# Dilated attention's cached K and V: each tile of 128 rows fetched as two transfers of 64 rows, to the even and to the odd partitions

## The chip, the core and the metric

The kernel runs on one core of one Trainium2 chip. The metric is the device time of one execution in microseconds. Three runs of the kernel before took 2652.87, 2647.1 and 2661.28 us; the median, 2652.87 us, is the time that the change is measured against.

## The reference

Two decoder layers are computed for a prompt of 512 positions and for a sample group of 8 sequences with 8 new positions each. The first layer is a recurrent mixer beside forgetting attention over paged caches ("fox" in the kernel), the second is dilated attention, and each is followed by an MLP. The change touches only the second layer's attention of the sample group over its past: 16 heads of 64, and a window buffer of 2048 rows of 1024 numbers (4 KB) for K and as many for V, for each of the 8 sequences.

```python
DIL_PAIRS = ((128, 1), (512, 4), (2048, 16))
def _dilated_gather(q, k_all, v_all, q_idx, d, span):
    idx = q_idx[:, None] - d * jnp.arange(span + 1)[None, :]
    ...
    s = jnp.einsum('nqhd,nqkhd->nqhk', q, kg).astype(f32) * ATTN_SCALE
    ...
    o = jnp.einsum('nqhk,nqkhd->nqhd', pr, vg.astype(f32)) / den[..., None]
    return m, den, o
...
        k_all = jnp.concatenate([past_k.astype(k.dtype), k], axis=1)
        v_all = jnp.concatenate([past_v.astype(v.dtype), v], axis=1)
        q_idx = past_k.shape[1] + jnp.arange(T)
        stats = [_dilated_gather(q, k_all, v_all, q_idx, d, w // d) for w, d in DIL_PAIRS]
    y = _mix_branches(stats).reshape(B, T, D_C).astype(h.dtype) @ w_out
```

The three branches are mixed by their softmax denominators, so a key that two branches see counts twice. The last 512 past rows are read whole by the first two branches. Of the 1536 rows ahead of them only the third branch reads any: every sixteenth row counted back from each of the 8 queries, which is rows 0 to 7 of every group of 16.

## The kernel before, in words

All work is written out by hand in blocks, one program for each engine, which wait on semaphores for one another. The blocks in order are: inputs and conditioning, the fox layer (prompt, then its past, `attend_past` called from `fox`), the recurrent mixer, the first MLP, the dilated layer (`dilated`, L2515 to L2639), its output projection, the second MLP and the stores.

**Tiles of the past.** A sequence's K comes as 10 tiles of 128 rows, 512 KB each, one row to a partition. Tiles 0 to 5, called early here, take 16 groups each, from each group its rows 0 to 7: sixteen runs of eight rows (32 KB) whose starts lie 64 KB apart. Tiles 6 to 9, called late here, take 128 rows that lie in one run. V comes in the same way. `load_tile` (L2527) makes the two loaders; each tile is one transfer (L2538) that adds 16 to a semaphore. `dilated_keys` (L138) says which past row lies in which tile and partition; the table `lc_past` (L117), the logarithm of how many branches see a key, is built from it, and it is the only place where the order of rows within a tile matters.

**The order of the work.** `attend_past` (L1181) runs over the 80 K tiles, 10 for each of 8 sequences, in half tiles of 512 columns, which it calls turns: 160 of them. For a turn TensorE transposes four 128x128 blocks (L1281), ScalarE makes their fp16 upper part (L1363), VectorE the lower part (L1383), and TensorE multiplies both by the queries (L1292 to L1294), two turns behind. Scores go to a softmax over the sequence (L1392 to L1430, with one maximum across partitions on GpSimd, L1267), and 20 turns behind the transposes TensorE multiplies by V (L1323).

**The queues.** K has four buffers (the tile `vTd`), V has eight (`vslot`). SyncE issues K: for tile t it waits until the transposes of tile t - 4 are done, then issues (L1254 to L1256). GpSimd issues V: for tile t it waits until TensorE has used up tile t - 8 (L1240 to L1249), and on the same queue it takes the maximum across partitions once in ten tiles. The first four K tiles are issued earlier, while the prompt's attention of this layer still runs (`first_reads`, L2542). Two of the last V tiles are issued by SyncE into K buffers.

**How a consumer knows a tile is there.** It waits for a multiple of `LANDED` (K) or `V_LANDED` (V) on the buffer's semaphore; both default to 16 (L1181, used in L1225 to L1238 and L1277).

**The fox layer's past** goes through the same `attend_past`. Its K tile is two pages of 128 rows of 2 KB; each page is one transfer of 256 KB into every other partition, two rows (4 KB) to a partition:

```python
eng.dma_start(dst[a:P:2, :], src[ds(page, 1), :, :].rearrange("a (p e) n -> (a p) (e n)", e=2)).then_inc(done, 16)
```

That is L1515, called with `LANDED=32`. Fox's V comes mostly by indirect transfers from GpSimd (L1525), of 128 partitions each.

Of the kernel before, what the change touches and what calls it, by code (L numbers as in the profile page):

```python
# [13 lines left out]
P = 128  # L14
# [4 lines left out]
NDEC = NSEQ * NNEW  # L19
# [29 lines left out]
def shape_constants():  # L49
# [62 lines left out]
    dist = (3 * P + i)[:, None] - far  # L112
    odd["lc_prompt"] = log_count(dist, dist >= 0)
    keys = dilated_keys()
    q = np.arange(NNEW)
    dist = (WIN + q)[None, None, :] - keys.T[:, :, None]
# [20 lines left out]

def dilated_keys():  # L138

    early = (np.arange(96)[:, None] * 16 + np.arange(8)[None, :]).reshape(6, P)  # L140
    return np.concatenate([early, 1536 + np.arange(512).reshape(4, P)])

class Steps:
# [17 lines left out]
def build_trunk(nc, I, O):  # L162
# [6 lines left out]
    def sem(name):  # L169
        count[0] += 1  # L170
        live.append(nc.alloc_semaphore(name=f"{name}_{count[0]}"))
        return live[-1]
# [2342 lines left out]
    def dilated():  # L2515
        with ExitStack() as outer:
            odd_consts = sb(outer, "odd_consts", [P, width(at_od)])
            R = {k: odd_consts[:, o:o + n] for k, (o, n) in at_od.items()}
# [4 lines left out]
            K_home = [flat(vT)[:, i * 1024:(i + 1) * 1024] for i in range(4)]  # L2523
            k_in = [sem(f"k_in{i}") for i in range(4)]
            oc_in = sem("oc_in")

            def load_tile(name):  # L2527

                src = I[name][0].rearrange("b w h d -> b w (h d)")
                early = src.rearrange("b (g r) n -> b g r n", r=16)  # L2530

                def load(eng, n, dst, done):
                    seq, tile = divmod(n, DILT)
                    if tile < 6:
                        a = early[seq:seq + 1, tile * 16:(tile + 1) * 16, 0:8, :].rearrange("a g r n -> (a g) r n")
                    else:
                        a = src[seq:seq + 1, 1536 + (tile - 6) * P:1536 + (tile - 5) * P, :].rearrange("a w n -> (a w) n")
                    eng.dma_start(dst[:, :], a).then_inc(done, 16)  # L2538
                return load
            load_k, load_v = load_tile("state_dil_k"), load_tile("state_dil_v")  # L2540

# [7 lines left out]
            with ExitStack() as sc:  # L2549
# [70 lines left out]
                def stores(sp, a_out, d_out):  # L2620
# [15 lines left out]

            attend_past(DILT, 2, 2, 4, 8, 0, 0, (QB, QH, QL), KNEW, VNEW, load_k, load_v,
                        lambda s, t0, n: R["lc_past"].rearrange("p (t q) -> p t q", t=DILT)[:, t0:t0 + n, :].unsqueeze(2).to_broadcast([P, n, 16, 8]),
                        lambda s: R["lc_new"][0:NDEC, 8 * s:8 * s + 8].unsqueeze(1).to_broadcast([NDEC, 16, 8]), K_home, k_in)  # L2639

    def add_and_store():
# [42 lines left out]
    with top:  # L2685
        with ExitStack() as even:
            decay = sb(even, "decay", [P, NSEQ, 8, PAGES])
            recycling(load_and_turn)(decay)
            recycling(fox)(decay)
        recycling(rwkv)()  # L2690
        recycling(mlp)(UP0, DOWN0, 1)
        recycling(dilated)()
        recycling(project_mixed)(ODOUT, 2)
        recycling(mlp)(UP1, DOWN1, 3)
        recycling(add_and_store)()
# [34 lines left out]
```

## Time and profile before

| | |
|---|---|
| median of three runs | 2652.87 us |
| span of the profiled execution, first to last instruction | 2628.4 us |
| median less that span (launch and end, outside of the trace) | 24.5 us |
| TensorE (PE) busy, share of the span | 2264.2 us, 86% |
| VectorE (DVE) busy | 1440.4 us, 55% |
| ScalarE (ACT) busy | 872.6 us, 33% |
| GpSimd (POOL) busy | 342.1 us, 13% |
| bytes moved by transfers | 392.62 MB, 149 GB/s over the span |

The profile gives the span of the execution that it shows and no other time for it. PE is TensorE's multiplications, PEld its weight loads, SP is SyncE, whose queue issues transfers. A line such as L1281 is a line of the kernel. The page cuts the span into 40 slices of 65.7 us. "DMA share" is the mean busy share of the core's 16 DMA engines; it can come out a little over 1 in a short stretch, since a packet counts where it starts. The dilated layer's past, from its first transpose to the last, lies between 1810 and 2102 us, and its last products end a little before 2118 us.

### The profile page before, as it was taken

What the parts mean: (1) busy time and instruction counts of PE and PEld (TensorE: products, weight loads), DVE (VectorE), ACT (ScalarE), POOL (GpSimd) and SP (SyncE); (2) the same over time, 40 slices, a digit from 0 to 9 for tenths busy, and PEclk for the clock granted to TensorE, in tenths of its full rate; (3) what the DMA queues carried; (4) which work ended last, traced back from release to release, by engine and by line L of the source; (5) the groups of instructions that cost most, each with busy time, mean ns of one, the idle gap of its engine ahead of it and who ended that gap; (6) DMA issues with size and microseconds to landing.
All of it is one profiled execution on the core that took longest, in us unless ns stands there. A gap on an engine that the chain in (4) does not pass through costs nothing. (4 is left out here: it accounts for less than half of the span.)

```text
span 2628.4 us, 63413 instructions
## 1 busy us (share of the span) xinstructions
PE 2264.2 (86%) x26373; PEld 1765.9 (67%) x26373; DVE 1440.4 (55%) x2317; ACT 872.6 (33%) x1577; POOL 342.1 (13%) x434
## 2 busy tenths in 40 slices
PE   6788888888978987799999989997777776999998
PEld 3566777776737864577777757655666654777776
DVE  2436788885565546654422365476666657453223
ACT  2335444442231222333312221165333323333222
POOL 2003233331000000111100000033111110111000
PEclk8898899998978987899999989998878888999999
DMA  7323899995250034123233224444999921332331
GB/s 251 107 81 124 282 380 381 375 379 189 74 192 19 4 105 132 56 73 89 80 97 89 88 79 138 145 129 111 267 288 278 277 82 39 91 88 81 89 89 61
DMA packets 306664, 392.62 MB, mean 149 GB/s; under 512 B 23680, under 2 KB 224714, under 8 KB 306404
## 3 DMA queue, kind: packets, MB, share of 16 engines
q1 hardware_dynamic: 276580, 282.15, 35.0%
q0 software_dynamic: 29824, 106.71, 12.4%
q8 instruction: 198, 3.24, 0.5%
q14 instruction: 62, 0.51, 0.1%
HBM read 378.11 MB, written 10.70 MB: 148 GB/s over the span
## 5 line engine op out<-in xcount | busy, mean ns | idle before, releaser
L836 PE MATMUL bank<-yT,WH 128*128 128x288 f16 x3200 | 533.0, 290 | 45.9 <-DVE yT L690 34.6
L836 PEld LDWEIGHTS bank<-yT,WH 128*128 128x128 f16 x3200 | 314.2, 99 | 144.8 <-issue 48.8
L900 DVE SCALAR_TENSOR_TENSOR WL<-wring,WH 128x1024 f16<-128x1024 f32 x194 | 255.1, 1319 | 258.4 <-ACT WH L880 258.3
L1383 DVE TENSOR_TENSOR KL<-bank,KH 128x512 f16<-128x512 f32 x416 | 281.0, 687 | 174.5 <-ACT KH L1363 166.2
L1363 ACT CAST KH<-bank 128x512 f16<-128x512 f32 x416 | 242.3, 584 | 360.5 <-PE bank L1281 358.5
L836 PE MATMUL bank<-uT,WH 128*128 128x288 f16 x2048 | 338.2, 288 | 10.6 <-DVE WL L900 10.6
L836 PE MATMUL bank<-yT,WL 128*128 128x288 f16 x1600 | 331.8, 290 | 0.0
L880 ACT ACTIVATE WH<-wring 128x1024 f16<-128x1024 f32 x194 | 203.5, 1054 | 266.2 <-PE bank L836 221.4
L836 PEld LDWEIGHTS bank<-uT,WH 128*128 128x128 f16 x2048 | 201.6, 99 | 63.4 <-DVE WL L900 11.2
L836 PE MATMUL bank<-uT,WL 128*128 128x288 f16 x1024 | 210.9, 288 | 0.0
L836 PE MATMUL bank<-hT,WH 128*128 128x288 f16 x960 | 164.0, 295 | 29.1 <-DVE hT L727 18.7
L836 PEld LDWEIGHTS bank<-yT,WL 128*128 128x128 f16 x1600 | 158.4, 99 | 42.0
L1281 PE MATMUL bank<-cst,vTd 128*128 128x128 f32 x640 | 125.9, 330 | 50.1 <-DMA vTd<-in_state_dil_k 48.1
L1323 PE MATMUL bank<-vslot,ST 128*16 128x128 f32 x2720 | 111.4, 315 | 27.3 <-ACT ST L1368 25.2
L836 PEld LDWEIGHTS bank<-hT,WH 128*128 128x128 f16 x960 | 96.1, 101 | 57.0 <-DVE WL L900 30.2
L1281 PEld LDWEIGHTS bank<-cst,vTd 128*128 128x128 f32 x640 | 82.5, 165 | 61.9 <-DMA vTd<-in_state_dil_k 54.7
L1292 PE MATMUL bank<-QH,KH 128*128 128x16 f16 x1024 | 104.2, 172 | 23.0 <-DVE KL L1383 22.5
L836 PEld LDWEIGHTS bank<-uT,WL 128*128 128x128 f16 x1024 | 100.8, 98 | 26.2
L1525 POOL DMA_INDIRECT vslot<-in_cache_fox_v,vrow_of x91 | 93.9, 1032 | 148.9 <-PE bank L1323 127.0
L957 DVE TENSOR_SCALAR rd<-bank 128x288 f32<-128x288 f32 x64 | 29.2, 457 | 148.7 <-PE bank L836 148.7
L1292 PEld LDWEIGHTS bank<-QH,KH 128*128 128x128 f16 x1024 | 88.3, 98 | 32.9 <-DVE KL L1383 30.1
L954 POOL TENSOR_TENSOR uT<-qa,uT 128x288 f32 x64 | 54.5, 852 | 406.4 <-ACT uT L948 406.4
(457 smaller groups left out, 3967.9 us busy)
## 6 DMA issues: line engine op xcount, KB each, us to landing
wring<-in_ada_w SPq DMA_DIRECT2D x96, 512.0 KB, 4.6
vTd<-in_state_dil_k SPq DMA_DIRECT2D x80, 512.0 KB, 12.7
vslot<-in_state_dil_v POOLq DMA_DIRECT2D x78, 512.0 KB, 12.8
yT<-in_cache_fox_k SPq DMA_DIRECT2D x128, 256.0 KB
krows<-in_cache_fox_k SPq DMA_DIRECT2D x128, 256.0 KB
wring<-in_mlp_up SPq DMA_DIRECT2D x64, 512.0 KB, 4.1
wring<-in_mlp_down SPq DMA_DIRECT2D x64, 512.0 KB, 3.9
wring<-in_ev_w_in SPq DMA_DIRECT2D x26, 512.0 KB, 3.8
```

The source lines that it names most:

```text
L836: last = nc.tensor.matmul(bank[b + h][:, 0:HALF], w[s % 2][:, c, :], x[:, s % parts * KC + c, h * HALF:(h + 1) * HALF], start=(s % parts = ...
L880: nc.scalar.mul(WH[s % 2][:, :, :], w[:, :, :], WSCALE).then_inc(high_ok, 1)
L900: nc.vector.scalar_tensor_tensor(WL[s % 2][:, :, :], w[:, :, :], WSCALE, WH[s % 2][:, :, :], ALU.mult, ALU.subtract).then_inc(w_free, 1)
L954: nc.gpsimd.tensor_tensor(chunk_at(rest, oc, 0, HALF), qa[:, :], chunk_at(high, oc, 0, HALF), ALU.subtract).then_inc(rest_a, 1)
L957: nc.vector.tensor_scalar(rd[:, :], ps[:, 0:HALF], 0.0, 0.5 / WSCALE, ALU.max, ALU.mult).then_inc(relu_d, 1)
L1281: last = nc.tensor.transpose(b[:, j * P:(j + 1) * P], K[t % KR][:, 512 * part + j * P:512 * part + (j + 1) * P], ident)
L1292: nc.tensor.matmul(o, KH[i][:, jc], QH[:, v, j, :], start=True, stop=False)
L1323: last = nc.tensor.matmul(o[32 * j:32 * j + 16, 256 * e:256 * e + P], st[:, u, 16 * j:16 * j + 16], rows[:, 512 * part + j * P:512 * part ...
L1363: nc.scalar.copy(KH[i][:, :], turned[n % NT][:, :]).then_inc(hi_out, 1)
L1383: nc.vector.tensor_tensor(KL[i][:, :], turned[n % NT][:, :], KH[i][:, :], ALU.subtract).then_inc(lo_out, 1)
L1525: nc.gpsimd.indirect_dma_start(dst[:, :], None, v_rows, bass.IndirectOffsetOnAxis(ap=vrow_of[:, n:n + 1], axis=0), bounds_check=320 * PAGE ...
```

## The change

Each tile is issued as two transfers of 64 rows: the first goes to partitions 0, 2, 4, ... 126, the second to 1, 3, 5, ... 127. Of an early tile the first transfer takes rows 0 to 3 of each group, the second rows 4 to 7. Of a late tile the first takes its first 64 rows, the second the other 64. Each transfer adds 16, so a consumer waits for multiples of 32. `dilated_keys` is reordered to match. It holds for K and V, on SyncE's and GpSimd's queues alike. No other instruction is added, removed or moved.

```diff
 def dilated_keys():
-    early = (np.arange(96)[:, None] * 16 + np.arange(8)[None, :]).reshape(6, P)
-    return np.concatenate([early, 1536 + np.arange(512).reshape(4, P)])
+    early = (np.arange(96)[:, None] * 16 + np.arange(8)[None, :]).reshape(6, 16, 2, 4).transpose(0, 1, 3, 2).reshape(6, P)
+    late = 1536 + np.arange(512).reshape(4, 2, 64).transpose(0, 2, 1).reshape(4, P)
+    return np.concatenate([early, late])
...
                 def load(eng, n, dst, done):
                     seq, tile = divmod(n, DILT)
-                    if tile < 6:
-                        a = early[seq:seq + 1, tile * 16:(tile + 1) * 16, 0:8, :].rearrange("a g r n -> (a g) r n")
-                    else:
-                        a = src[seq:seq + 1, 1536 + (tile - 6) * P:1536 + (tile - 5) * P, :].rearrange("a w n -> (a w) n")
-                    eng.dma_start(dst[:, :], a).then_inc(done, 16)
+                    for half in range(2):
+                        if tile < 6:
+                            a = early[seq:seq + 1, tile * 16:(tile + 1) * 16, 4 * half:4 * half + 4, :].rearrange("a g r n -> (a g) r n")
+                        else:
+                            first = 1536 + (tile - 6) * P + 64 * half
+                            a = src[seq:seq + 1, first:first + 64, :].rearrange("a w n -> (a w) n")
+                        eng.dma_start(dst[half:P:2, :], a).then_inc(done, 16)
...
-                        lambda s: R["lc_new"][0:NDEC, 8 * s:8 * s + 8].unsqueeze(1).to_broadcast([NDEC, 16, 8]), K_home, k_in)
+                        lambda s: R["lc_new"][0:NDEC, 8 * s:8 * s + 8].unsqueeze(1).to_broadcast([NDEC, 16, 8]), K_home, k_in, LANDED=32, V_LANDED=32)
```

## Rows read from the trace of the kernel before

**Rows 1.** The page: span, granted clock, DMA share and rate in 40 slices.

```profile
span 2628.4 us, 63413 instructions
...
PEclk8898899998978987899999989998878888999999
DMA  7323899995250034123233224444999921332331
GB/s 251 107 81 124 282 380 381 375 379 189 74 192 19 4 105 132 56 73 89 80 97 89 88 79 138 145 129 111 267 288 278 277 82 39 91 88 81 89 89 61
```

**Rows 2.** Waits from 1803 to 2125 us: total us, times, longest us.

```profile
PEld bank L1281 <- DMA vTd<-in_state_dil_k: 54.7, 39, 4.1
PE bank L1281 <- DMA vTd<-in_state_dil_k: 48.1, 35, 4.0
...
PE bank L1323 <- ACT ST L1368: 25.2, 8, 3.7
```

**Rows 3.** Busy time by stretch: dilated past, fox past, the low-clock start.

```profile
core 0: us, PE busy (x) PEld busy (x) DVE busy (x) ACT busy (x) POOL busy (x), PEclk, DMA share, GB/s
1812.00:2112.00 300.00, 223.73 (x4048) 197.39 (x4052) 189.28 (x331) 104.89 (x183) 45.16 (x85) 0.79 1.00 274
...
290.00:590.00 300.00, 253.21 (x5249) 223.73 (x5250) 240.76 (x389) 139.39 (x241) 112.52 (x113) 0.94 0.99 373
...
1826.00:1836.00 10.00, 7.30 (x84) 6.81 (x84) 3.27 (x6) 2.92 (x5) 0.00 (x0) 0.50 1.03 283
```

**Rows 4.** The page's DMA issues: count, KB each, median us to landing.

```profile
vTd<-in_state_dil_k SPq DMA_DIRECT2D x80, 512.0 KB, 12.7
vslot<-in_state_dil_v POOLq DMA_DIRECT2D x78, 512.0 KB, 12.8
yT<-in_cache_fox_k SPq DMA_DIRECT2D x128, 256.0 KB
```

**Rows 5.** Four stretches of the dilated past: two mixed, two with late tiles.

```profile
1945.00:1960.00 15.00, 12.06 (x240) 10.80 (x238) 9.12 (x19) 4.96 (x9) 2.09 (x4) 0.84 1.03 281
...
1955.00:1966.00 11.00, 7.72 (x128) 6.66 (x125) 7.30 (x17) 3.70 (x8) 2.18 (x4) 0.69 1.03 273
...
1896.20:1898.40 2.20, 2.20 (x49) 2.10 (x48) 1.27 (x2) 1.60 (x3) 0.98 (x2) 1.00 1.03 413
...
1932.40:1934.40 2.00, 2.00 (x47) 1.88 (x46) 1.62 (x4) 1.32 (x3) 1.00 (x2) 1.00 1.02 406
```

**Rows 6.** DMA issues from 1727 to 1896.4 us: the two streams' counts.

```profile
vTd<-in_state_dil_k SPq DMA_DIRECT2D x28, 512.0 KB, 11.5
vslot<-in_state_dil_v POOLq DMA_DIRECT2D x21, 512.0 KB, 10.8
```

**Rows 7.** SyncE's queue: two input loads at the program's start, the first K tiles.

```profile
1.92 0.43 SPq L404 DMA_DIRECT2D xrow<-in_x_prompt  x1
2.39 0.57 SPq L405 DMA_DIRECT2D xrow<-in_x_sample  x1
...
L2538 SPq DMA_DIRECT2D vTd<-in_state_dil_k x4: 913/1367/2160, 1727.2 to 1731.0; - x4
```

**Rows 8.** The stretches in which those three loads are what moves.

```profile
6.00:10.50 4.50, 0.45 (x5) 0.35 (x4) 0.23 (x1) 0.00 (x0) 0.91 (x1) 1.00 1.02 414
11.10:12.10 1.00, 0.00 (x0) 0.00 (x0) 0.00 (x0) 0.00 (x0) 0.99 (x2) 1.00 0.98 195
...
1735.50:1740.50 5.00, 3.65 (x15) 2.16 (x14) 1.98 (x7) 4.63 (x16) 1.94 (x4) 0.66 1.04 261
```

**Rows 9.** Issue durations (ns min/median/max) of both streams, and SyncE's waits in the stage.

```profile
L2538 SPq DMA_DIRECT2D vTd<-in_state_dil_k x80: 327/536/2160, 1727.2 to 2087.8; - x80
...
L2538 POOL DMA_DIRECT2D vslot<-in_state_dil_v x78: 515/530/737, 1810.9 to 2109.1; - x78
...
SPq L2538 <- PE bank L1281: 248.7, 78, 7.4
...
POOL vslot L2538 <- PE bank L1323: 178.3, 35, 9.5
```

**Rows 10.** Durations of the transposes, ns min/median/max.

```profile
L1281 PE MATMUL bank<-cst,vTd x640: 272/273/477, 1810.5 to 2101.8; 128*128 128x128 f32 x160
```

## Prediction

> **What bounds the kernel now.** I read the page's 40 slices first [rows 1]. The transfers keep the 16 engines nine tenths busy or more in two places, slices 6 to 9 (the fox layer's past) and 28 to 31 (the dilated layer's past), but at different rates: 375 to 381 GB/s in the first, 278 to 288 in the second. So in the dilated past the transfers are full without being fast. Then the waits [rows 2]: TensorE's transposes waited 48.1 us for K to land, in 35 waits, which is the largest wait of that engine there; next are 25.2 us for the exponentials, a wait of the sequence's end that no transfer ends. Then the stage as one stretch [rows 3]: in the 300 us from 1812 to 2112 TensorE is busy for 223.7, the DMA share is 1.00 and 274 GB/s arrive. The stage therefore ends when its bytes have arrived: 76 K tiles (80 less the four fetched ahead) and 80 V tiles, 156 tiles of 524 KB, are 81.8 MB, and at 274 GB/s that is 298 us.
>
> Why is it slow? Three comparisons. (a) Both pasts are built of 4 KB pieces, fox's K in transfers of 256 KB to every other partition, the dilated K and V in 512 KB to 128 partitions [rows 4]; the fox stretch runs at 373 GB/s at a share of 0.99 [rows 3], though its transfers are the smaller ones. So size is not it. (b) Within the dilated past the rate is not even. Up to 1896.4 us 28 K and 21 V tiles had been issued [rows 6], of which some four of each are still on their way, since a tile lands 11 to 12 us after its issue and K has only four buffers: K is at tile 6 of its third sequence, the first late one, and V at tile 9 of its second, a late one too. In these 2.2 us 413 GB/s arrive, and ten tiles of each stream later, at 1932.4 us, 406; in the stretches between, where at least one stream brings early tiles, 273 to 281 [rows 5]. (c) The first four K tiles, all early, are fetched while nothing else is moved, and they too get only 261 [rows 7, 8]. So the slowness belongs to early tiles, not to two queues being mixed, and a late tile beside an early one is held back with it.
>
> An early and a late tile differ only in their source: sixteen runs of eight rows, or one run. That can act in two ways: by where the rows are read, 64 KB apart, or by how the rows are then dealt out to the 16 engines, and so by which partitions are written at one moment. The start of the program speaks for the second [rows 7, 8]: the prompt's input, 128 partitions, arrives at 414 GB/s; the sample's input behind it, one run of 256 KB to 64 neighbouring partitions, at 195, with the engines as busy (0.98). A source of one run, and yet half the rate: which partitions are written together is worth a factor of two here. And fox's transfer, one run of the same 256 KB to 64 partitions that lie two apart, shares in 373 GB/s [rows 3].
>
> The Trainium skill ("SBUF — State Buffer", Door 1) says why that could be: four neighbouring partitions share a write port, and partitions 0 to 63 reach only 8 of the 16. The trace agrees in the factor (195 against 414).
>
> **The change part by part.** 
>
> What an early tile costs then is not in the trace, so I bound it. Nothing gained: the rate stays at 261 to 281 [rows 5, 8], mean 271, or 1.93 us a tile. All gained: fox's 373 [rows 3], 1.41 us a tile. Fox's row is nearest in its destinations, but its source is one run; the present rows are nearest in their source. I take the middle, 1.67 us, a saving of 0.26 us a tile.
>
> - Early tiles in the stage: 44 of K (48 less four) and 48 of V, 92. 92 x 0.26 = 24 us.
> - Late tiles, 64: a late one alone keeps its rate (its transfers become what fox's are: one run of 256 KB to every other partition). The eight stretches like that at 1896.4 us hold about 8 x 2.2 us at some 0.4 MB a us, 7 MB or 13 tiles; the other 51 move beside early ones and gain half as much a tile, 51 x 0.13 = 6.6 us.
> - Together 30.6 us of transfer time. TensorE waited 48.1 us for K [rows 2], so all of it can be collected; what is late next are the exponentials (25.2 us), which stay.
> - More issues: SyncE 76 more in the stage at 0.54 us, 41 us, on a queue that waits 248.7 us for transposes there; GpSimd 78 more at 0.53 us, 41 us, beside 178.3 us of waiting for TensorE [rows 9]. Behind GpSimd's issues stands the maximum across partitions, at most 0.53 us later. A tile's second half is issued half a microsecond after the first; three more tiles are in the queue before it and landing takes 12.7 us [rows 4], so that is covered. If the cover went (transfers no longer the bound), SyncE's 0.54 us would show in each K tile, up to 41 us. I cost it at 0.5 us, at the first tile.
> - Twice as many completions: no row prices one. Fox's past has 64 rows per transfer for its K and still gives 373 GB/s [rows 3], which bounds it at little; 0 is taken.
> - TensorE's clock: the mean in the stage is 0.79, in fox's past 0.94, and from 1826 to 1836 us, where TensorE worked 7.3 of 10 us, it is 0.50, that is 1.2 GHz [rows 3]. At that level a transpose takes up to 477 ns for 273 [rows 10]. Shorter waits could give some of this back; none is counted, and it sets the far end of the range.
> - `dilated_keys` changes a table that is built before the launch: nothing.
>
> Sum: 2628.4 - 30.6 + 0.5 = 2598.3 us of span; the median of the runs lies 24.5 us above the span before (2652.87 less 2628.4), so **2622 us**. The profile gives no other time for its own execution, so I carry that distance over.
>
> A rule of the Trainium skill speaks against the change: "DMA: Bandwidth & Descriptors", Rules for kernel authors, says of two transfers to disjoint partition halves not to bother, since both use the same 16 engines, and to use one of 128 partitions. By it the sum would be 0 and the time 2653. The trace agrees that both halves use the same engines (share 1.00) but shows that full engines may move 261 or 414 GB/s, so it does not settle this.
>
> **The rivals.**
>
> 1. *All of it.* Early tiles reach fox's rate. The 81.8 MB would need 219 us, less than TensorE's work and its other waits, 300 - 48 = 252 us; the transposes' wait of 48.1 us goes and TensorE is the bound: 2605 us, and some 10 us less if the clock comes back, 2595. For it: fox's identical destinations at 373. Against: the sixteen groups remain, and an engine still moves between two neighbourhoods. 0.15.
> 2. *Nothing.* The read side sets the rate. The sixteen runs still start 64 KB apart and the rows of a group are still read in the same order, 0 to 3 and then 4 to 7, so nothing changes on that side: 2653 us, 5 either way for the doubled completions. Or crowding is a matter of chance between engines, equally likely with short bursts. For it: the only named difference of late tiles is their source, and no row separates source and dealing out. Against: the sample's input, one run, at 195. 0.24.
> 3. *Slower.* A transfer of 64 rows gives each engine four rows instead of eight; if these are dealt out so that two engines write the same neighbourhood for all of the transfer, as I read the sample's input, the stage falls towards 195 GB/s, late tiles included. Midway between the isolated early tiles (261) and that (195), 228 GB/s, the 81.8 MB take 359 us instead of 298: +61, 2714 us. It decides as soon as the stage's rate falls under 274. For it: V comes from GpSimd's queue, where the trace has no direct transfer of this shape. Against: fox's K. 0.11.
>
> That the change doesn't do what it says can be left aside: the issues double by the code alone.
>
> **How the numbers follow.** The forecast, early tiles partly relieved (2605 to 2640 us), gets 0.50; with the three rivals that makes 1.00. About 0.5%, or 13 us, is what a measurement of this kernel can tell from no change, so faster means under 2639.6 us and slower over 2666. Faster: 0.50 less 0.01 that falls short of the mark, and 0.15, so 0.64. Same: 0.24 and that 0.01, 0.25. Slower: 0.11. The range has to hold the forecast, all of rival 1 but its far tail, and rival 2: 2595 to 2659 us leaves out rival 3 and the tails, about 0.17. The likeliest sign's own range is 2595 to 2640.
>
> **What would show it.** In the profile after: the stage's rate above 274 GB/s, near 305, at a DMA share still near 1; the isolated four K tiles above 261, which is the cleanest sign of all, since nothing else moves there; 413 still reached where late tiles meet; the wait of the transposes for K down from 48.1 to about 18 us; 160 and about 156 issues of 256 KB; fox's past unchanged at 373. An isolated rate that stays at 261 makes the picture of the partitions wrong and rival 2 right. An isolated rate that rises while the stage's does not would mean that mixing the two streams, not the tile, sets the pace. A rate under 261 is rival 3.

## The result and the profile after

The changed kernel takes 2638.91 us (median of 20 runs, 2617.45 to 2645.94), the kernel before, on the same chips, 2651.46 us (20 runs). The ratio is 0.9946 with a 95% interval of 0.9930 to 0.9962: some 14 us faster, 10 to 19. The medians differ by 12.6 us. It went the way that was forecast, but by less than half: from 2652.87 to 2622, some 31 us, had been predicted.

The page's slices, to be read beside [rows 1]:

```profile
span 2634.1 us, 63573 instructions
...
PEclk8899899998977977899999989999888888999999
DMA  7423899996350015123323324452999931332331
GB/s 245 113 77 126 301 358 361 357 352 237 89 193 18 4 43 186 49 73 88 91 78 97 89 71 137 137 160 68 283 286 287 285 92 34 94 88 80 89 89 60
```

The span shown is longer than before (2634.1 against 2628.4 us) though the runs are shorter, because the profile before caught an unusually short one. The fox layer, which the change does not touch, moves 373 GB/s in its stretch there [rows 3]; the profiles of this kernel and of the ten below have 349 to 363. Here it is 358, and the dilated past starts 15.7 us later. In the profile after, the run takes 2635.9 us for a span of 2634.1, so what lies outside of a trace is 1.8 us. With as much, the execution profiled before took about 2630 us, less than any of the twenty runs that were timed (2637.96 and more): so most of the 24.5 us that the table before calls launch and end is not that. The forecast took the 24.5 off and put it back, so it cancels there. I compare the stage alone. Its waits (total us, times, longest), beside [rows 2]:

```profile
PEld bank L1282 <- DMA vTd<-in_state_dil_k: 49.2, 35, 3.6
PE bank L1282 <- DMA vTd<-in_state_dil_k: 43.3, 30, 3.5
...
PE bank L1324 <- ACT ST L1369: 22.5, 8, 3.7
```

The lines of the kernel have moved by one to three. The largest wait is still that for K, 43.3 us where it was 48.1. Then stretches, beside [rows 3, 5, 8]: the K tiles fetched alone, the stage, fox, and two stretches in which late tiles of both streams meet (the columns are those of [rows 3]), and last the kernel before in a stretch of the stage:

```profile
1751.00:1756.00 5.00, 3.65 (x16) 1.98 (x12) 2.16 (x7) 4.71 (x16) 2.17 (x4) 0.68 1.04 269
1828.00:2108.00 280.00, 210.81 (x3889) 186.64 (x3890) 182.05 (x315) 101.94 (x177) 80.67 (x157) 0.82 1.01 285
290.00:590.00 300.00, 245.47 (x5060) 214.04 (x5058) 230.41 (x381) 131.58 (x234) 108.61 (x110) 0.95 0.97 358
1907.00:1909.00 2.00, 2.00 (x44) 1.86 (x43) 1.66 (x3) 1.38 (x4) 1.31 (x3) 1.00 1.04 416
1942.20:1944.40 2.20, 2.20 (x45) 1.96 (x37) 1.37 (x3) 1.17 (x2) 1.66 (x4) 1.00 1.04 413
...
1812.00:2100.00 288.00, 216.09 (x3884) 190.70 (x3884) 181.20 (x314) 102.07 (x178) 43.47 (x82) 0.79 1.01 276
```

Late tiles keep their 413 to 416 GB/s. Early tiles alone get 269 where 261 stood in [rows 8]; the engines are as full as ever. Most of what the prediction looked for moved the way it said, but little: the stage 285 GB/s where 305 was looked for, the wait for K 43.3 us where some 18 were, and the main quantity, the early tile's rate, has hardly moved. The transposes and the issues, beside [rows 9, 10]:

```profile
L1282 PE MATMUL bank<-cst,vTd x640: 272/273/477, 1826.2 to 2109.0; 128*128 128x128 f32 x160
...
L2541 SPq DMA_DIRECT2D vTd<-in_state_dil_k x160: 471/595/2625, 1743.0 to 2096.2; - x160
...
L2541 POOL DMA_DIRECT2D vslot<-in_state_dil_v x156: 500/527/727, 1826.7 to 2116.4; - x156
...
SPq L2541 <- PE bank L1282: 177.5, 75, 6.7
```

From the first transpose to the last it is 282.8 us where it was 291.3 (1810.5 to 2101.8 in [rows 10]); a kernel below that takes as long as the one before has 284.5, so one profile each does not measure the gain. SyncE's queue still waits 177.5 us for transposes, so the doubled issues are covered.

### The profile page after: what moved, and what is told of

Its sections match the earlier page's. It is cut to its first block and busy times, and to the rows that moved or that the text cites. A ratio compares the mean times of both kernels' runs of the same rounds, so it can differ in the third digit from the quotient of the medians.

```text
span 2634.1 us, 63573 instructions
## 1 busy us (share of the span) xinstructions
PE 2263.2 (86%) x26373; PEld 1761.8 (67%) x26373; DVE 1437.3 (55%) x2317; ACT 868.8 (33%) x1577; POOL 380.8 (14%) x512
## 5 line engine op out<-in xcount | busy, mean ns | idle before, releaser
L1282 PE MATMUL bank<-cst,vTd 128*128 128x128 f32 x640 | 123.2, 325 | 45.8 <-DMA vTd<-in_state_dil_k 43.3
```

The lines of the kernel that those rows point to most:

```text
L1282: last = nc.tensor.transpose(b[:, j * P:(j + 1) * P], K[t % KR][:, 512 * part + j * P:512 * part + (j + 1) * P], ident)
```

## The experiments

Theory D says that an early tile is slow because of how its rows are dealt out to the engines, so that the engines crowd some partitions. Theory R says that it is slow because its runs lie 64 KB apart in memory. No view shows which engine writes which partition, so the dealing itself is inferred from rates. In each pair of rows below, the first is the stretch in which the first four K tiles are fetched alone, the second the stage; columns as in [rows 3]. The stage's rate in a single profile scatters by some 3% (the first run below has 284 where the kernel before has 276, at the same time). A stretch of tiles alone, moved by half a microsecond, gives up to 12 GB/s more or less (the change's 269 becomes 281 or 262). So verdicts rest on the ratios and on larger differences of rate. The code cuts show the loader; the table of keys and the number that a consumer waits for follow in each kernel where they have to.

**Runs 36 KB apart.** The first experiment leaves the dealing and changes the distance.

```diff
-                        a = early[seq:seq + 1, tile * 16:(tile + 1) * 16, 0:8, :].rearrange("a g r n -> (a g) r n")
+                        nines = src[:, 144 * tile:144 * tile + 144, :].rearrange("b (g r) n -> b g r n", r=9)
+                        a = nines[seq:seq + 1, :, 0:8, :].rearrange("a g r n -> (a g) r n")
```

> The kernel before with one change: an early tile's sixteen runs of eight rows start 36 KB apart instead of 64 KB (rows 0 to 7 of groups of nine, so the attention reads other past rows than the reference does). Transfers, partitions and the way rows are dealt to engines stay as before. Theory D (dealing: which partitions are written together sets an early tile's rate): nothing changes, the four K tiles fetched alone stay at 261 GB/s (255 to 270), the stage at 270 to 280, the time within 0.5% of before. Theory R (reading: runs 64 KB apart in memory are what is slow): the four tiles rise to 380 to 414 GB/s, the stage ends earlier by 30 to 48 us, the time is 1.2% to 1.8% under before.

```profile
1757.00:1762.00 5.00, 3.71 (x14) 2.23 (x14) 1.96 (x7) 4.47 (x15) 1.77 (x4) 0.66 1.03 247
1834.00:2116.00 282.00, 213.78 (x3902) 190.86 (x3900) 181.91 (x314) 102.69 (x178) 42.96 (x81) 0.79 1.01 284
```

Ratio 1.0005 (0.9988 to 1.0023), and 247 GB/s alone, under the 255 to 270 expected: nothing gained. The distance of 64 KB is not the cause.

**Rows 64 KB apart, dealt in one step.** The opposite: the distance stays and becomes the distance of every single row, but the source is one regular step.

```diff
-    early = (np.arange(96)[:, None] * 16 + np.arange(8)[None, :]).reshape(6, P)
-    return np.concatenate([early, 1536 + np.arange(512).reshape(4, P)])
+    spaced = np.arange(P)[None, :] * 16 + np.arange(8)[:, None]
+    rest = (1536 + np.arange(32)[:, None] * 16 + np.arange(8, 16)[None, :]).reshape(2, P)
+    return np.concatenate([spaced, rest])
...
-                    if tile < 6:
-                        a = early[seq:seq + 1, tile * 16:(tile + 1) * 16, 0:8, :].rearrange("a g r n -> (a g) r n")
+                    if tile < 8:
+                        a = early[seq:seq + 1, :, tile, :].rearrange("a g n -> (a g) n")
                     else:
-                        a = src[seq:seq + 1, 1536 + (tile - 6) * P:1536 + (tile - 5) * P, :].rearrange("a w n -> (a w) n")
+                        g = 96 + 16 * (tile - 8)
+                        a = early[seq:seq + 1, g:g + 16, 8:16, :].rearrange("a g r n -> (a g) r n")
```

> Same bytes and rows as the kernel before, one transfer of 128 partitions per tile, other tiles: tiles 0 to 7 take one row of each of 128 groups (128 rows, each 64 KB after the last, a source of one regular step), tiles 8 and 9 take rows 8 to 15 of sixteen groups each (runs of eight rows 64 KB apart, as an early tile of before). Theory D: a source of one step is dealt like a late tile, so the four K tiles fetched alone reach 380 to 414 GB/s though every row lies 64 KB from the next; eight of ten tiles are fast, the stage is TensorE's, 30 to 55 us shorter, ratio 0.980 to 0.989. Theory R: single rows 64 KB apart are as slow as runs 64 KB apart or slower, 261 GB/s or less alone, and the time is before's or longer, ratio 1.00 to 1.02.

```profile
1745.00:1748.50 3.50, 2.33 (x17) 1.25 (x14) 2.07 (x6) 3.50 (x13) 2.05 (x4) 1.00 0.96 378
1822.00:2082.00 260.00, 205.63 (x3896) 182.73 (x3895) 179.80 (x314) 102.33 (x177) 42.09 (x78) 0.83 0.94 307
```

Ratio 0.9861 (0.9834 to 0.9889), 378 GB/s alone. The rows are the same, each farther from the next than before, and they arrive nearly half as fast again. Theory R falls. Theory D stands, but this pair alone changes the shape of the source and does not show the partitions at work; the lower and upper halves below do.

**The change's two halves.** First the early tiles alone are split (the cut shows it against the changed kernel), then the late ones alone; a consumer waits for 32 where a tile comes in two transfers and for 16 where it comes in one.

```diff
-                    for half in range(2):
-                        if tile < 6:
+                    if tile < 6:
+                        for half in range(2):
                             a = early[seq:seq + 1, tile * 16:(tile + 1) * 16, 4 * half:4 * half + 4, :].rearrange("a g r n -> (a g) r n")
...
+                            eng.dma_start(dst[half:P:2, :], a).then_inc(done, 16)
+                    else:
+                        a = src[seq:seq + 1, 1536 + (tile - 6) * P:1536 + (tile - 5) * P, :].rearrange("a w n -> (a w) n")
+                        eng.dma_start(dst[:, :], a).then_inc(done, 16)
```

> Only the change's early tiles: two transfers of 64 rows for tiles 0 to 5, one of 128 for tiles 6 to 9. If the gain of 0.54% comes from the early tiles' shorter bursts (theory D with little smoothing: isolated tiles 269 GB/s for 261), this has nearly all of it: ratio 0.993 to 0.997. If it comes from finer turns between the two queues or from late tiles, it has half or less: 0.997 to 1.00.

> Only the change's late tiles: two transfers of 64 rows for tiles 6 to 9, one of 128 for tiles 0 to 5. Theory D: a late tile has no bursts to shorten, so nothing, ratio 0.998 to 1.002; late tiles alone keep 400 GB/s and more. If smaller transfers by themselves mix the two queues better, about 0.4 of the change's gain: 0.996 to 0.999.

Early tiles alone, then late tiles alone (the stretch of the first four K tiles of each):

```profile
1753.00:1758.00 5.00, 3.65 (x16) 1.99 (x12) 2.22 (x7) 4.71 (x15) 2.23 (x4) 0.69 1.04 267
...
1750.50:1755.50 5.00, 4.05 (x16) 2.37 (x18) 2.33 (x7) 4.34 (x16) 1.42 (x3) 0.66 1.03 251
```

Early: 0.9963 (0.9939 to 0.9987). Late: 1.0018 (1.0000 to 1.0036). The gain is the early tiles'; splitting the late ones gains nothing, and its interval leaves room for a cost of up to 0.36%. The transposes' wait for K says the same: 48.1, 48.0 and 47.9 us in three kernels whose early tiles come whole (before, runs 36 KB apart, late tiles split), 43.3 and 40.7 in the two in which they come in halves.

**Lower and upper half.** The same 64 rows, to partitions 0 to 63 and 64 to 127. The third and fourth rows are stretches in which both streams bring late tiles, the fastest of this kernel and the slowest full one of the change (a tile is 128 packets of 4 KB, so counting each queue's packets tells where a stream is).

```diff
-                        eng.dma_start(dst[half:P:2, :], a).then_inc(done, 16)
+                        eng.dma_start(dst[64 * half:64 * half + 64, :], a).then_inc(done, 16)
```

 Theory D: the four K tiles fetched alone fall to the sample input's 195 GB/s (180 to 215); the stage, mixed from two queues that may be in different halves, falls to 200 to 250 GB/s, 30 to 110 us longer, ratio 1.011 to 1.042. If partitions did not matter and the change's gain came from smaller transfers: 269 GB/s and 0.9946 as with the change.

```profile
1755.50:1760.50 5.00, 3.34 (x18) 1.73 (x18) 3.42 (x10) 4.93 (x18) 2.13 (x4) 1.00 1.03 254
1832.00:2150.00 318.00, 228.71 (x3930) 202.10 (x3932) 184.10 (x315) 103.23 (x178) 78.84 (x155) 0.74 1.02 252
...
1964.40:1969.30 4.90, 2.94 (x37) 2.73 (x36) 3.98 (x6) 1.51 (x3) 0.00 (x0) 0.53 1.03 289
...
1848.50:1851.80 3.30, 3.10 (x34) 2.88 (x35) 1.21 (x4) 1.17 (x2) 0.00 (x0) 0.50 1.01 363
```

Ratio 1.0122 (1.0080 to 1.0165): which partitions the halves take decides whether the split gains or loses. The loss in the stage comes with the late tiles. They read the same rows in transfers of the same size as in the change, and where both streams bring them they get 232 to 289 GB/s, with full engines, where the change has 363 to 405 in seven such stretches (252 in one in which its engines are not full, 0.77). Nothing but the partitions differs, so these decide. Alone, though, the early tiles get 254, and I had expected 195. I had treated a transfer as if it ended before the next begins. If the engines run on from one into the next, a lower and an upper half overlap: four rows in one neighbourhood, four in another, which is the early tile of before. That fits, but no run shows it; the 195 of [rows 8] belongs to a transfer with nothing of the other half behind it.

**Quarters.** Four transfers of 32 rows, to every fourth partition.

```diff
-                    for half in range(2):
+                    for part in range(4):
...
-                            a = early[seq:seq + 1, tile * 16:(tile + 1) * 16, 4 * half:4 * half + 4, :].rearrange("a g r n -> (a g) r n")
+                            a = early[seq:seq + 1, tile * 16:(tile + 1) * 16, 2 * part:2 * part + 2, :].rearrange("a g r n -> (a g) r n")
...
-                        eng.dma_start(dst[half:P:2, :], a).then_inc(done, 16)
+                        eng.dma_start(dst[part:P:4, :], a).then_inc(done, 16)
```

> The change taken one step on: four transfers of 32 rows, to every fourth partition, so that of an early tile an engine writes one row in one neighbourhood, then one in the next. If shorter bursts are smoothed on the way (the prediction's picture: from 261 to 269 at half the burst), a burst of one row should show it: the four K tiles alone at 300 GB/s or more, ratio 0.980 to 0.990. If crowding does not depend on the length of a burst (two engines share two neighbourhoods and meet half of the time however often they change): 255 to 285 GB/s alone, and with twice the transfers again the time is 0.995 to 1.003 of before.

```profile
1756.00:1758.50 2.50, 1.15 (x8) 1.07 (x7) 1.79 (x5) 2.49 (x11) 1.93 (x4) 0.82 0.77 241
1834.00:2102.00 268.00, 208.95 (x3880) 184.96 (x3878) 179.82 (x313) 101.81 (x177) 155.05 (x307) 0.81 1.00 297
```

Ratio 0.9922 (0.9894 to 0.9951): between the two expectations, and the interval overlaps the change's. Alone the engines are busy for only 0.77, since SyncE needs four issues a tile. 241 / 0.77 = 313 GB/s cannot be set beside the rates of full engines: in this stretch the median packet of 4 KB took 159 ns, as in a fast tile, and 258 in the kernel before. The stage can be read instead, where both streams bring early tiles and the engines are full. The slowest and the fastest of six such stretches (the stage's first is left out, since it fills the buffers), in the kernel before, the change and the quarters:

```profile
1871.70:1885.00 13.30, 10.69 (x192) 9.70 (x190) 7.40 (x16) 4.38 (x8) 0.57 (x2) 0.74 1.03 267
1908.70:1921.40 12.70, 10.71 (x186) 9.77 (x186) 6.85 (x13) 3.83 (x7) 1.02 (x2) 0.73 1.03 291
...
2067.20:2080.30 13.10, 10.72 (x193) 9.84 (x192) 6.34 (x12) 3.71 (x7) 3.07 (x6) 0.74 1.03 270
1884.30:1896.20 11.90, 8.66 (x198) 8.15 (x195) 7.80 (x16) 4.08 (x8) 2.16 (x5) 1.00 1.04 290
...
1926.00:1937.40 11.40, 9.21 (x189) 8.44 (x184) 7.51 (x16) 4.10 (x7) 4.80 (x10) 0.85 1.04 293
1890.10:1900.20 10.10, 8.26 (x157) 7.51 (x156) 5.07 (x9) 3.30 (x6) 3.20 (x7) 0.66 1.05 322
```

Quarters are faster there, and halves are not: 270 to 290 GB/s with the change lies within 267 to 291 before.

**Cut by columns.** Is it a burst's bytes or its rows (a burst being what an engine is thought to write in one neighbourhood before it moves on)? Two transfers of 512 columns have the change's bytes per burst but four rows.

```diff
-                    eng.dma_start(dst[:, :], a).then_inc(done, 16)
+                    for c in (0, 512):
+                        eng.dma_start(dst[:, c:c + 512], a[..., c:c + 512]).then_inc(done, 16)
```

> The kernel before with every tile cut by columns instead of rows: two transfers of all 128 partitions, 512 columns (2 KB a row) each. An engine writes four rows of one neighbourhood and then four of the next, as before, but 8 KB a burst instead of 16 KB, as many bytes as the change's two rows. If a burst's bytes decide what the way to the partitions can smooth: as the change, 265 to 280 GB/s alone (before 261, change 269), ratio 0.993 to 0.998. If the number of rows (or switches per row) decides: as before, 255 to 263 alone, ratio 0.998 to 1.004, with the doubled transfers as a cost.

```profile
1755.00:1760.00 5.00, 3.41 (x19) 1.74 (x19) 3.44 (x9) 4.87 (x18) 2.07 (x4) 1.00 1.07 261
1832.00:2112.00 280.00, 198.16 (x3708) 175.40 (x3710) 169.72 (x298) 97.53 (x170) 78.21 (x146) 0.80 1.00 271
```

The second run cuts the change's own transfers by columns in the same manner. Its last two rows are again the slowest and the fastest stretch in which both streams bring early tiles.

> The change with each of its transfers cut by columns as well: four transfers per tile, 64 rows of 512 columns. A burst is two rows of 2 KB, 4 KB in all, as many bytes as one row in the run with quarters (about 300 GB/s for each busy share of 1 alone, 297 in the stage, ratio 0.992). If bytes decide: about 290 to 315 GB/s for a share of 1 alone, stage 290 to 300, ratio 0.989 to 0.995. If rows decide: about 269, stage 285, ratio 0.995 to 1.000.

```profile
1757.50:1760.00 2.50, 1.19 (x10) 0.62 (x7) 1.79 (x8) 1.98 (x6) 1.35 (x3) 1.00 0.86 273
1836.00:2106.00 270.00, 206.50 (x3750) 182.94 (x3748) 173.01 (x303) 98.86 (x171) 153.02 (x295) 0.77 0.96 283
...
1931.10:1939.40 8.30, 6.18 (x127) 5.55 (x128) 3.67 (x7) 1.89 (x5) 3.36 (x7) 0.79 1.06 285
1893.90:1902.70 8.80, 7.43 (x151) 6.95 (x150) 4.23 (x7) 2.92 (x5) 4.24 (x9) 0.65 1.05 319
```

By columns the ratio is 1.0005 (0.9981 to 1.0029), as before; even and odd by columns 0.9964 (0.9936 to 0.9991), as the change or a little worse. That speaks for the rows. But where both streams bring early tiles and the engines are full, the second run gets 285 to 319 GB/s, as the quarters do with the same bytes in a burst, and not the 270 to 290 of the change with the same rows. That speaks for the bytes. (Alone, its 273 / 0.86 = 317 comes from engines that are not full and cannot be used.) Both fast kernels also make four transfers of a tile instead of two, which no run separates from the bytes. I leave this question open.

**What is to be had.** Every tile read as one run of 128 rows:

```diff
-                    if tile < 6:
-                        a = early[seq:seq + 1, tile * 16:(tile + 1) * 16, 0:8, :].rearrange("a g r n -> (a g) r n")
-                    else:
-                        a = src[seq:seq + 1, 1536 + (tile - 6) * P:1536 + (tile - 5) * P, :].rearrange("a w n -> (a w) n")
+                    a = src[seq:seq + 1, tile * P:(tile + 1) * P, :].rearrange("a w n -> (a w) n")
```

> The kernel before with every tile read as a late one: 128 rows in one run, tile t from row 128 t on (so rows that the reference uses are left out and others read in their place). It shows what is there to be had when no tile is crowded. Theory D with TensorE as the next bound (the prediction's first rival): four K tiles alone at 400 GB/s, the stage's DMA share under 0.95, the transposes' wait for K under 10 us, the stage 40 to 60 us shorter, ratio 0.977 to 0.985. If the read side had a limit of its own in mixed streams: stage at 274 to 300 GB/s and ratio over 0.99.

```profile
1740.50:1744.00 3.50, 2.31 (x16) 1.23 (x14) 2.14 (x7) 3.50 (x12) 2.14 (x4) 1.00 0.97 391
1817.00:2044.00 227.00, 193.00 (x3889) 172.32 (x3888) 177.32 (x311) 102.22 (x177) 42.07 (x79) 0.88 0.93 351
```

Ratio 0.9758 (0.9713 to 0.9803), some 64 us: a little more than the first rival's 48 to 58. The transposes' wait for K is 3.7 us. TensorE's mean clock in the stage rises with it, from 0.79 to 0.88.

**A faster version.** The rows of `spaced_rows`, whose last two tiles are cut into single steps too; tiles 8 and 9 wait for 64.

```diff
+                        for part in range(4):
+                            a = early[seq:seq + 1, 96:128, 4 * tile - 24 + part, :].rearrange("a g n -> (a g) n")
+                            eng.dma_start(dst[part:P:4, :], a).then_inc(done, 16)
```

> As spaced_rows, with the last two tiles of a sequence also cut into sources of one regular step: four transfers of 32 rows 64 KB apart, to every fourth partition. If such a transfer is dealt so that each engine keeps to its own neighbourhood, every tile is fast: stage rate 310 GB/s or more, the transposes' wait for K under 12 us, ratio 0.979 to 0.985. If 32 rows are dealt two by two in order (an engine writes one row in one neighbourhood and one in the next), these two tiles stay slow, and the ratio is that of spaced_rows, 0.984 to 0.990.

```profile
1744.50:1748.00 3.50, 2.26 (x14) 1.44 (x14) 1.99 (x7) 3.50 (x12) 1.71 (x3) 1.00 0.98 385
1821.00:2060.00 239.00, 194.74 (x3862) 173.38 (x3860) 178.30 (x312) 101.95 (x176) 62.82 (x121) 0.87 0.92 333
```

Ratio 0.9808 (0.9773 to 0.9843), 2596.63 us: the reference's rows, at most of the gain that `all_runs` shows. The transposes' wait for K is 13.1 us in it, where under 12 was expected. Its interval still touches that of `spaced_rows`, so what the last two tiles add is not settled.

## Why the prediction was half right

- **What bounds the kernel: right.** The dilated past ends when its bytes have arrived, and its early tiles are slow. `all_runs` shows what that is worth, 2.4%. (The page's slices of the dilated past run from 267 to 288 GB/s, not from 278; nothing hangs on it.)
- **Destination, not source: right.** The pair of runs with 36 KB and with single steps of 64 KB rules out the distance: runs of eight rows at a shorter distance, 247 GB/s; single rows at the longer one, 378. The late tiles of the lower and upper halves show the partitions at work: the same source, 232 to 289 GB/s for 363 to 405. So the second rival's cause falls, though its rate, an early tile that gains nothing, came close. That the engines crowd neighbourhoods of partitions is the reading that fits; no view shows it. The Trainium skill ("DMA: Bandwidth & Descriptors", The descriptor swizzle) says that a transfer of 128 partitions is dealt so that each engine writes partitions of one port. The Trainium skill ("DMA: Bandwidth & Descriptors", Why a DMA increments its semaphore by 16 and not by 1) says that the slowest dimension of source and destination decides how many engines a transfer uses. By that rule both kinds of tile use 16 engines, and neither section says that a source of sixteen groups is dealt otherwise. That it is, is my reading of the two together; the rates fit it: whole tiles alone get 378 to 391 GB/s where the source's slowest dimension is 128, and 247 to 261 where it is 16.
- **The size of the early tile's term: wrong, and this is the step that failed.** "I take the middle, 1.67 us, a saving of 0.26 us a tile." Alone, an early tile with bursts of four rows got 261, 251, 247, 254 and 261 GB/s in five kernels (before, late tiles split, nines, lower and upper, columns), mean 255, 2.06 us; with bursts of two rows 269 and 267 (the change, early tiles split), mean 268, 1.96 us. That is 0.10 us, not 0.26. The packets agree: in these stretches the median one of 4 KB took 258, 262 and 267 ns with whole early tiles (before, late tiles split, nines), 248 and 251 with halves. Put into the prediction's own sum: 92 x 0.10 + 51 x 0.05 = 11.8 us, and the medians differ by 12.6 (2651.46 less 2638.91). That they come so close is luck: pair by pair the tile's gain is 0.06 us (261 to 269) to 0.14 (249, the mean of 251 and 247, to 267), and where both streams bring early tiles, the stage shows no gain at all (267 to 291 GB/s before, 270 to 290 after). Where in the stage the 0.5% is gained stays open. The middle between two far ends had no row behind it. The fox row, at which one end was set, has the same destinations but a source of another shape, one run instead of sixteen, and its 373 stands in that one profile alone (349 to 363 in the others). Quarters show that my "any queue on the way smooths" can hold for a burst of one row (293 to 322 GB/s in the stage); for two it does not show there.
- **Late tiles: right** that a late tile alone keeps its rate (413 and 416). The doubled completions, taken at 0, are not shown to be free: the run with late tiles split allows a cost of up to 0.36%.
- **Issues: right.** 595 and 527 ns against 540 and 530 expected, on queues that still wait.
- **The third rival** did not come in this change, but it exists: with lower and upper halves the stage falls to 252 GB/s, late tiles included, and the kernel loses 1.2%.
- **The rule that spoke against the change.** The Trainium skill ("DMA: Bandwidth & Descriptors", Rules for kernel authors) advises one transfer of 128 partitions rather than two to disjoint halves; by it the change would have had no gain. Measured are -0.5% for even and odd, +1.2% for lower and upper, and -1.4% for single steps in one transfer: the number of transfers alone does not decide here, but which rows each brings to which partitions.

## What to carry to other kernels

When transfers fill the engines at a rate far under what another stage reaches, compare the access patterns of the two, tile for tile, and look for a stretch in which one kind moves alone. A source of one regular step with as many rows as partitions moved at 378 and 385 GB/s here even when its rows lay 64 KB apart; sixteen short runs got 247 to 261, although they read in larger pieces. So choose which rows make a tile by the shape of the transfer, and let the table that names the keys follow, rather than cut the transfer and hope that its bursts are smoothed.

## What was not expected of the hardware

- Two transfers to 64 neighbouring partitions each, lower and upper, issued one behind the other, got 254 GB/s together, where a single one got 195 [rows 8]. That they overlap is inferred.
- An issue on SyncE's queue costs by shape: 0.33 us for 128 rows of one step, 0.54 for sixteen runs of eight rows [rows 9], 0.59 in the median for the transfers of 64 or 32 rows here, to neighbouring partitions too (fox's 64 rows, one run to every second partition, take 0.48). At four issues of 0.59 us a tile of 524 KB takes 2.4 us to issue, and the queue itself became the limit of tiles fetched alone (a share of 0.77).
- Halving a burst from four rows to two gave 5% of rate to tiles fetched alone (255 to 268) and none that shows where both streams bring early tiles (267 to 291 and 270 to 290). Halving it again gave 293 to 322 there. Why the step lies there is not explained by the runs.
